# A two-layer hybrid decoder on eight cores: block 2's attention norm waits for the last readers of its buffers, and the five orders are new

### What is the reference?

```python
# layer 0
h = rms_norm(x, a_norm)
z, xBC, dt = split(h @ in_proj)                 # 2048 | 2048+1024+1024 | 32
xs, B, C = split(silu(causal_dwconv4(xBC)))
dt = softplus(dt + dt_bias)                     # 32 heads of 64, 8 groups, state 128
y = ssd_chunked(xs, dt, -exp(A_log), B, C) + xs * D
x = x + group_rms_norm(y * silu(z), gnorm, 8) @ out_proj
x = x + conv_ffn(x, 0)      # silu(dwconv3(h @ Wg)) * (h @ Wv) @ Wd, width 2816
# layer 1
k, v = split(rms_norm(x, kv_norm) @ w_kv + b_kv)          # 4 heads of 64
k = rotary(rms_norm(k, k_norm))
q = rotary(rms_norm(rms_norm(x, b_norm) @ w_q + b_q, q_norm))   # 16 heads
x = x + sliding_window_sink_attention(q, k, v, sinks) @ w_o + b_o   # window 128
x = x + conv_ffn(x, 1)
```

### What does the change do?

Three things, of which two are in the code. First, ACT's norm steps of block 2 for t = 0 and 1 no longer wait for the end of block 3's out-projection, but for the last reader of the buffer that each overwrites: t = 0 for the SiLU that reads the accumulators of block 3's last group, t = 1 for the group norm's matmul of that group. Second, DVE's write into `sb_ybuf` gets the wait on the out-projection that it had through the norm. Third, all five strings of `ORDER` are replaced; the same steps stand in them, in another order.

```diff
                     if t >= 2:
                         act.wait_ge(*an_tr.of(b, t - 2))
                     elif b == NBLK - 2:
-                        act.wait_ge(*o_mm.of(NBLK - 1, 1, 3))
+                        act.wait_ge(*(sil.of(NBLK - 1, 7, 3) if t == 0 else gn_mm.of(NBLK - 1, 7)))
                     elif b == NBLK - 1:
                         act.wait_ge(*rot_v.of(b - 1, 9, 2))
...
                     for t in R4:
                         dve.wait_ge(*an_tr.of(b, t))
+                        if b == NBLK - 2:
+                            dve.wait_ge(*o_mm.of(NBLK - 1, 1, 3))
                         if b == NBLK - 1:
...
 ORDER = {
     "PE": """
...
-isfsfffffffifisfsisfsisffsfsfsfffisisfsffsfsfsffsfsfffsffffsoooooooonnananaaffaaffaaaffaaaaaafffaaaaffffaaaaafffaaaffffa
+isfsfffffiifsffsisfsisfsfsfsffffsiisffsffsffsfsfsfsfffsfffsoooonoooonnaanaaffafafaaafaaaaaaffaaafffafffaaaaafffaaaaffaf
```

More of the change, by code:

```diff
@@ L200 @@
     "PE": """
[L201 to L204, removed]
@@ L216 @@
[L216 to L220, removed]
@@ L227 @@
[L227 to L241, removed]
@@ new lines @@
+fsifffsisisisfsffisisfsiffsiisisffsisfsfsisfffffisisisisffsffsiisfsffisisfsfsffnssfnssnnaaaaaaasaaaaaiaasioaoaaaaaoaaaao
+aaaiaaiaoaaaoaoaoaaiiaaiaiaaaxaiaaaiaxsiaaaixaiaaaxaiiaaaxaxxaassxiisxxxiissxsisffffiffffsfffsfffffsfsffffsfffffffffffsf
+sfsiffffffsifsiiffisifsfsffsfffffsffffffffsfffffffffsfififffsiisfsfsiisfffsffisffisfsiifffsfsisffsisisffffisfffsiisfsffs
+fffffsffisfffsffifffsiisiisffsisffsffsiffsffiiffffffffsfsfsffssfffnsnnaansaaaasaaasaisaooaaaaoaaaaoaaaiaaaaaiaaiaoaaaoao
+aoaiaaaiaiaaaiaaaaiaxaaaixaisxaaaiaiaaaxaissiaaaxaxxaaiixxsxisixsxsfsffissfsisfffffsffffffsffffsfiisfffiiffisfffsfsffsif
@@ new lines @@
+isfffisiffifsfffffsiiffsfffsiiisffsisfsffsfffsffiiffffffsiiffffffsifisfsfsfffffisffffffffffsfsifffffffffiffsfsfsfsfsffsf
+isfsffffffiifsffsisfsisfsfsfsffffsiisffsffsffsfsfsfsfffsfffsoooonoooonnaanaaffafafaaafaaaaaaffaaafffafffaaaaafffaaaaffaf
+fffaaaffffffaffafffafffafaaafaffaaafffafaaafxxfafffaafaaffaaafafffaaafffffaafaafafaaxfxxfffffffnxnxxnnaaaafaffaafaafffff
+aaffaffffaaaaaaffffaaaffaaaffaaafaaaffffafafaffaffffaffafaaafafaaafffafaaafxxfafaaaffaafaafxxfaffaaafafaaafafffaaffffxxx
+ffxxxfxffxffffffffffffffffffffffffffffffffffffffffffffffffffffffffffffffffffffff""",
+    "ACT": """
```

68 lines of the change are left out of this document (42 added, 26 removed).

### What does the profiler show before the change?

One profiled execution on the slowest core, in us unless ns is written; L12 is line 12 of the kernel. 1 busy time (PEld: TensorE's weight loads), 2 busy tenths in 40 slices (PEclk: granted clock), 3 DMA queues, 4 the chain that ended last, 5 costly groups with the idle time before them and its releaser, 6 DMA issues.

```text
span 1913.1 us, 33305 instructions; the slowest of 8 cores (1894.4 to 1913.1 us)
## 1 busy us (share of the span) xinstructions
PE 1791.0 (94%) x10024; PEld 825.4 (43%) x10024; DVE 1370.4 (72%) x2059; ACT 1152.4 (60%) x1812; POOL 202.5 (11%) x428
## 2 busy tenths in 40 slices
...
GB/s 200 191 215 216 208 240 230 206 236 210 133 127 121 172 148 119 227 121 223 178 151 140 214 213 233 244 161 179 206 101 112 175 105 130 91 177 83 155 165 149
DMA packets 97741, 330.25 MB, mean 173 GB/s; under 512 B 11616, under 2 KB 14688, under 8 KB 97568
## 3 DMA queue, kind: packets, MB, share of 16 engines
...
...
## 4 chain that ended last, share of the span: by engine, by line
PE 69%; DMA 10%; DVE 8%; issue 6%; ACT 5%; POOL 1%; DVEq 0%; SPq 0%; ACTq 0%; POOLq 0%
PE ps_ps L728 40%; PE ps_ps L929 11%; PE ps_ps L885 5%; DMA sb_ring_fw<-w 4%; DMA w<-sb_ring_fw 3%; PE ps_ps L1058 3%; DVE sb_maccw L1587 2%; PE ps_ps L841 1%; PE ps_ps L1015 1%; PE ps_ps L1033 1%; DMA w<-sb_ring_mw 1%; PE ps_ps L723 1%; PE ps_ps L986 1%; PE ps_ps L1019 1%; PE ps_ps L1036 1%
## 5 line engine op out<-in xcount | busy, mean ns | idle before, releaser
L728 PE MATMUL ps_ps<-sb_hF,sb_ring_fw 128*128 128x512 bf16 x2464 | 555.2, 380 | 5.4 <-DVE sb_faccw L1706 2.6
L728 PE MATMUL ps_ps<-sb_hM,sb_ring_mw 128*128 128x512 bf16 x1536 | 360.9, 383 | 19.7 <-DVE sb_maccw L1587 13.4
L728 PEld LDWEIGHTS ps_ps<-sb_hF,sb_ring_fw 128*128 128x128 bf16 x2464 | 235.8, 98 | 292.8 <-issue 23.7
L1706 DVE SCALAR_TENSOR_TENSOR sb_faccw<-ps_ps,sb_cst,sb_faccw 128x512 f32<-128x512 f32 x352 | 260.1, 748 | 95.4 <-ACT sb_faccw L1324 82.5
L929 PE MATMUL ps_ps<-sb_ring_fw,sb_uF 128*128 128x512 bf16 x1408 | 319.1, 381 | 5.4 <-DMA sb_ring_fw<-w 5.2
L1587 DVE SCALAR_TENSOR_TENSOR sb_maccw<-ps_ps,sb_cst,sb_maccw 128x512 f32<-128x512 f32 x336 | 248.6, 747 | 30.7 <-ACT sb_maccw L1157 9.0
L728 PEld LDWEIGHTS ps_ps<-sb_hM,sb_ring_mw 128*128 128x128 bf16 x1536 | 144.6, 98 | 198.4 <-issue 45.8
L1324 ACT ACTIVATE sb_faccw<-ps_ps,sb_cst 128x512 f32<-128x512 f32 x176 | 134.9, 773 | 130.4 <-PE ps_ps L728 129.9
L929 PEld LDWEIGHTS ps_ps<-sb_ring_fw,sb_uF 128*128 128x128 bf16 x1408 | 134.4, 98 | 169.4 <-issue 18.9
L1720 DVE TENSOR_TENSOR sb_uF<-sb_uF,ps_ps 128x512 bf16<-128x512 bf16 x176 | 116.9, 680 | 28.5 <-PE ps_ps L728 26.5
L1337 ACT ACTIVATE sb_uF<-sb_faccw 128x512 bf16<-128x512 f32 x176 | 100.2, 620 | 45.2 <-DVE sb_faccw L1706 44.8
...
## 6 DMA issues: line engine op xcount, KB each, us to landing
sb_ring_fw<-w SPq DMA_DIRECT2D x165, 512.0 KB, 4.3
sb_ring_fw<-w POOLq DMA_DIRECT2D x119, 512.0 KB, 9.5
sb_ring_mw<-w SPq DMA_DIRECT2D x116, 512.0 KB, 6.5
w<-sb_ring_fw SPq DMA_DIRECT2D x76, 512.0 KB, 10.9
sb_ring_mw<-w POOLq DMA_DIRECT2D x32, 512.0 KB, 12.9
w<-sb_ring_mw SPq DMA_DIRECT2D x32, 512.0 KB, 9.8
sb_Er<-er_scr SPq DMA_DIRECT2D x28, 512.0 KB, 6.7
sb_xR<-x SPq DMA_DIRECT2D x16, 512.0 KB, 7.6
```

The costliest lines, as they stand in the source:

```text
L728: last = e.matmul(ps[:, bk, :], w[:, kc, :], src[:, kc, :], start=(kc == 0), stop=(kc == 7))
L1706: e.scalar_tensor_tensor(v, ps[:, bk, :], C(f"fcw{l}_{k}", j), v, OP.mult, OP.add).then_inc(*gtap_v.by(b, l, j, k - 1))
```

### How long did it take before?

| | us |
|---|---|
| median of 3 runs (lowest, highest) | 1914.13 (1913.29, 1914.81) |
| the profiled execution | 1914.62 |
| its span, core 5 (the slowest) | 1913.1 |
| span of the fastest core, core 2 | 1894.4 |
| PE busy, of the span of core 5 | 1791.0 |
| DVE, ACT, POOL busy | 1370.4, 1152.4, 202.5 |

### What did the forecast say?

PE, busy 94% of the time, was taken to bound the kernel. From 1914.62 us profiled, minus 8.7 gained behind block 3's out-projection, plus 0.4 lost within it, came 1906.3, or 1905.8 beside the median; range 1898 to 1918.

### Did it help?

New time over old: 0.9972, so close to no change.

| | before | after |
|---|---|---|
| median, us (lowest to highest) | 1913.5 (1911.05 to 1917.46, 9 runs) | 1908.5 (1906.1 to 1913.84, 8 runs) |
| ratio of the two | | 0.9972 (0.9959 to 0.9985) |
| the profiled execution, us | 1914.62 | 1907.83 |
| its span, slowest core | 1913.1 (core 5) | 1906.3 (core 4) |
| mean span of its eight cores | 1900.9 | 1897.9 |

About 5 us faster, where 8.3 had been forecast and 1898 to 1918 given as the range.

What follows compares the result with a forecast made beforehand.

Steps and rivals of the forecast that it cites:

- the likeliest case: Whole kernel: the forecast of 1905.8 us beside the median, own range 1901 to 1911, chance 0.60.
- the place: Block 3's out-projection to FFN (3,0)'s first projection, around 1400 to 1450 us: 8.7 us gained there.
- PE bounds the kernel: Whole kernel: PE is busy 94%; after 1450 it is nearly saturated, so an earlier start there ends earlier by as much.
- DVE's first product starts at T + 0.1: Behind block 3's out-projection, which ends at T: first product into `sb_ybuf` at T + 0.1 instead of T + 5.66.
- The chain takes 17.8 and loses the gap of 3.2: DVE's work before FFN (3,0): 17.8 us instead of 20.93, without its wait for PE's values; FFN starts at T + 18.15.
- PE waits 0.9 us for the transposes in the middle: Within block 3's out-projection: PE waits 0.9 us for ACT's norm, partly covering late weights; 0.4 us net loss.
- PE's clock rises here: At 1400 to 1450 us: granted clock should rise from 0.86 towards 1, worth nothing because DVE's chain sets the end.
- The strings elsewhere cost nothing: Other transitions, in blocks 0, 1 and 3: letters move by a place or two, costing nothing, within 3 us either way.
- SP's fetch holds rows and copies: Block 0: group 3's fetch delays rows and copies, the first by 14.2 us; booked at nothing, bounds 0 and 14.2.
- rival B: Block 0: SP's fetch delays rows and copies, the 14.2 us slip reaching PE whole; slower, 1920.0 us, chance 0.13.
- rival C: Block 0: the same delay lets casts go first, shortening the start by 5 to 10 us; 1896 to 1901, chance 0.05.
- Rival A: Behind block 3's out-projection: DVE's wait replaces ACT's and the 3.2 gap returns; no difference, 1911 to 1915, chance 0.22.

Runs made afterwards that it cites:

- e6_waits: The kernel before with the two changed waits alone, all strings old; ratio to before 0.9967, mean span 1899.3 us against 1905.1.
- e1_local: The kernel before with both new waits, and the new order only from block 3's out-projection to FFN (3,0)'s first projection; 1900.9 us against 1911.1.
- e5_after: The changed kernel itself run again, on the second chip, beside the kernel before; ratio to before 0.9988, mean span 1900.8 us against 1905.1.
- e2_nolocal: The changed kernel with the old waits and old order from block 3's out-projection to FFN (3,0)'s first projection; 1913.1 us, ratio to before 1.0010.
- e4_sp0old: The changed kernel with the old order of block 0's mixer on SP's queue alone; ratio to before 0.9953, mean span 1893.4 us against 1900.8.
- e3_block0old: The changed kernel with the old strings for block 0's mixer on all five engines; 1899.2 us, ratio to before 0.9927.
- e3_again: The same kernel as e3_block0old, run once more on the second chip; ratio to before 0.9948, mean span 1895.8 us against 1906.1.

### Why the prediction came out as it did

The direction and the range held. The forecast gain was 8.3 us, the measured one 5.0 by the medians of the first comparison and 4.3 in the mean of the cores on chip B. That the time lies within the likeliest case's 1901 to 1911 is in part luck: one term left its bounds, and the place gave more than it was booked with. By its steps:

- *PE bounds the kernel, and what starts earlier at 1450 ends earlier.* Right: from the FFN's first projection to the end it is 463.4 us before and 462.9 after, and the 17.4 is kept to the end in every kernel that has it.
- *DVE's first product starts at T + 0.1.* Right: 0.11.
- *The chain takes 17.8 and loses the gap of 3.2; the FFN starts at T + 18.15, 8.7 earlier.* Right in mechanism, 0.7 too small in size: T + 17.4, 9.3 earlier. No step is missing in the sum; it adds up durations, and DVE's instructions overlap a little: a scaling of 0.75 is followed after 0.67 (1428.71, 1429.38), and two additions take 0.75 together. From the first product's start to the last one's end the chain takes 17.0. e6_waits assigns 4.9 of the 9.3 to the waits and 4.5 to the order. The earlier start of 5.6 needs the order too: with the waits alone ACT norms block 2's first two tiles one after the other behind two of the FFN's, and the second is scaled behind T (1417.88 in e6_waits).
- *PE waits 0.9 us for the transposes in the middle, and the wait on weights covers part of it; 0.4 net.* The wait was 0.91, and 0.91 to 0.94 on all cores, with the rotary step as its cause (ACT's 6.24 behind DVE's `sb_cosT`); with the old strings ahead of the place, in e1_local, PE does not wait there at all. The out-projection's mean length went from 31.2 to 31.3 us, and was 30.7 in e5_after: nothing net, since PE's waits on weight tiles there fell from 2.0 us (mean of the eight cores) to 1.3, and to 0.9 in e5_after. The Trainium skill, ScalarE: Activation LUTs, "What ACT_TABLE_LOAD costs", would have a drain of about 1.38 us beside the table load; in the changed kernel too the logarithm starts 0.02 us after the load ends (1404.48 + 1.28, 1405.78).
- *PE's clock rises here and is worth nothing.* It rose: 0.86 to 0.97 (0.90 to 1.00 on the other seven cores). PE had been idle for 11.4 of these 50 us and is for 6.9 now. Two to four had been forecast; 2.02 of the rest is the wait on a weight tile, on this core hardly shorter than before (1.79 + 0.46).
- *The strings elsewhere cost nothing, within 3 us.* **This is the step that failed.** Up to the out-projection's end they cost 3.7 us on chip A (mean spans less what follows that end: 1903.7 - 26.46 - 462.80 for e2_nolocal, 1900.8 - 26.72 - 463.37 for before), 5.6 on chip B (1900.8 - 17.39 - 462.77 for e5_after, against 1905.1 - 26.72 - 463.37) and 6.8 in the first profiled pair; block 0's 4.4 and 5.0 are all of it on chip A and most of it on chip B. The prediction had put the letters that move by a place or two at nothing, bounded by 3 us.
- *SP's fetch holds rows and copies, with two us in hand.* The order of events was right: rows from 83.50 (84.5 forecast), copies from 86.31 (85.9). The rows were late by 1.15 us, although they landed faster than the earlier trace rows made expect: issued at 85.88 and used at 92.37, they took at most 6.5 us, not 11.1; PE had only come to them earlier, at 91.2 instead of 95.9. (By an estimate with the 2 us of the Trainium skill, DMA: Bandwidth & Descriptors, "Latency and other measured facts", they would have been there in time; they were not.) The weights were late by 0.31 at 108.44, and by 3.84 at 142.13. As means of the eight cores PE waited 1.1 us for rows and 1.8 for weights, against 0.3 and 1.5 before (there around 60 us), and only 0.35 and 0.5 in e5_after, the same kernel. So rival B's mechanism was there, at a fifth of its 14.2 at most, and e4_sp0old, with 1.1 us for SP's old order, is no more than that. One reading behind it was wrong: PE does not stand idle here mostly for weights. Of its 57.0 us of waits in the first 225 before, 34.5 end by a step of DVE, 20.2 by one of ACT and 1.8 by a DMA (means of the eight cores), so that casts that go earlier (rival C) had little to give.
- *Rival A* (DVE's wait takes the place, the gap returns in the chain) fell at the place, though the total came within 2.5 us of its lower end, 1911, from another cause.

What stays open is how the rest of block 0's 4.4 to 5.0 us comes about. PE's waits in the first 225 us add up to 57.0 us before, 58.1 after and 56.2 in e5_after (means of the eight cores), though their causes have changed places: the longest new one is of 4.7 us, for a DVE step, and others are shorter. In the profiled changed kernel the last addition of block 0's out-projection comes 3.4 us later than before, in e5_after 0.3 us earlier, and much of the delay arises only after 400 us, where the strings of the changed kernel and of e3_block0old are the same.

There it is not a wait. From FFN (0,0)'s first projection to the start of block 3's out-projection (means of the eight cores):

| | length, us | PE's waits in it | at 1.2 instead of 2.4 GHz |
|---|---|---|---|
| before | 1149.5 | 38.8 | 15.4 |
| A: e3_block0old | 1149.2 | 38.4 | 18.3 |
| A: e2_nolocal | 1155.1 | 38.8 | 29.2 |
| B: e3_again | 1156.4 | 37.9 | 34.8 |
| B: e5_after | 1157.8 | 37.5 | 38.4 |

The waits are the same, and the length goes with the time at the lower level. But e3_again, with block 0's old strings, has nearly as much of it as e5_after, and these two profiled executions end 0.7 us apart where their kernels' means are 5.0 apart; so the traces do not show that block 0's strings lower the clock. Over all executions e5_after has a mean granted clock of 0.9843 and e3_again one of 0.9866, which is 8.7 us more at the lower level and at most half of that in time: up to 4.4 of the 5.0 on chip B. On chip A e2_nolocal has 14.9 us more of it than e3_block0old, of which the place takes 10.7 in its trace; the other 4.2 can make up to half of the 4.4. Whether the strings bring this about, or something else does, no run separates.

Both e1_local (0.9936 and 0.9940) and e3_block0old (0.9927 and 0.9948) are faster than before and, by the cores' means on chip B, by 5 to 6 us than the changed kernel.
